# One long row per partition for the weight stream in DRAM

## The diff under test

The array `stream` is now one matrix of 128 rows. A row holds all columns of one partition and a gap of 512 bytes, 1,204,736 bytes in all, and each load reads its columns out of every row. Within a load, the rows began 16,896 bytes apart before (16 KB and the gap) for the large loads.

```diff
-CUTS = [0, PAIR // 2, *LOAD_AT[1:TAIL], *TAIL_AT]
...
             def fetch(lo, hi):
 
                 at = place(lo)
-                first = P * (lo + GAP * CUTS.index(lo))
-                rows_of = a["stream"][first:first + P * (hi - lo + GAP)].rearrange("(p n) -> p n", p=P)
-                return sp.dma_start(w[:, at:at + hi - lo], rows_of[:, 0:hi - lo])
+                return sp.dma_start(w[:, at:at + hi - lo], a["stream"][:, lo:hi])
...
-    "stream": (P * (CUTS[-1] + GAP * (len(CUTS) - 1)),),
+    "stream": (P, CHUNK_AT[-1] + GAP),
...
-        "stream": np.concatenate([np.pad(columns[:, lo:hi], ((0, 0), (0, GAP))).reshape(-1) for lo, hi in zip(CUTS, CUTS[1:])]),
+        "stream": np.pad(columns, ((0, 0), (0, GAP))),
```

## The computation

```python
for l in range(DEPTH):                                  # DEPTH = 2
    x = x + 0.5 * swiglu(rmsnorm(x, norm_g[l, 0]), ffn_w_in[l, 0], ffn_w_out[l, 0])
    h = rmsnorm(x, norm_g[l, 1])
    if l % 2 == 0:   # conv module (31 taps) beside a short gated conv (3 taps)
        m, ha, hb = conv_heads_mixer(h, hist_a[e], hist_b[e], mix_w_in[e], ..., mix_w_out[e])
    else:            # causal means over windows of 2/4/8/16 rows, then one 256x256 matrix per group
        m, hp = pool_mixer(h, hist_pool[o], pos0, pool_w[o], pool_b[o], pool_scale[o])
    x = x + m
    x = x + 0.5 * swiglu(rmsnorm(x, norm_g[l, 2]), ffn_w_in[l, 1], ffn_w_out[l, 1])
y = rmsnorm(x, final_norm_g)
```

## Baseline

| | before |
|---|---|
| median of 3 runs | 468.72 us |
| profiled execution, its own time | 470.87 us |
| span of the slowest core (core 7) in it | 468.9 us |
| spans of the 8 cores | 466.1 to 468.9 us |
| TensorE (PE) busy | 371.9 us, 79% |
| VectorE (DVE) / ScalarE (ACT) busy | 62.2 / 68.4 us |
| bytes moved, mean rate | 156.13 MB, 333 GB/s |
| weight queue, packets and bytes | 13,004, 154.95 MB |

### Profiler output for the unedited kernel

The page is one execution under the profiler, slowest core; times in us unless marked ns, Lnnn a source line. Parts: engine busy times, 40 slices in busy tenths (PEclk is TensorE's granted clock), DMA queues, the critical chain, the costliest instruction groups (busy, mean ns, idle before and its releaser), DMA issues.

```text
span 468.9 us, 5899 instructions; the slowest of 8 cores (466.1 to 468.9 us)
## 1 busy us (share of the span) xinstructions
PE 371.9 (79%) x2346; PEld 188.5 (40%) x2346; DVE 62.2 (13%) x199; ACT 68.4 (15%) x187; POOL 15.0 (3%) x26
## 2 busy tenths in 40 slices
PE   3888988999996699997767668767776689666785
PEld 3622335899992343332222222223222433223344
DVE  1300100110258911000000100000000210000001
ACT  2100000200276242011110100000200120000201
POOL 1000000000033300000000000000000000000000
PEclk9999999999998769999998989888988699989999
DMA  8999999999999999999999999999999999999993
GB/s 239 326 341 342 335 345 340 335 341 347 341 345 333 344 350 342 342 338 333 347 330 340 344 351 337 345 347 335 345 345 344 342 338 341 344 351 326 331 336 142
DMA packets 13538, 156.13 MB, mean 333 GB/s; under 512 B 1548, under 2 KB 2444, under 8 KB 4552
## 3 DMA queue, kind: packets, MB, share of 16 engines
q1 hardware_dynamic: 13004, 154.95, 97.1%
q10 hardware_dynamic: 508, 0.80, 0.6%
HBM read 154.85 MB, written 0.91 MB: 332 GB/s over the span
## 4 chain that ended last, share of the span: by engine, by line
DMA 43%; PE 36%; SPq 8%; issue 4%; DVE 3%; ACT 2%; another core or an unknown queue 2%; DVEq 0%; ACTq 0%
DMA w_sb<-stream 43%; PE psum L743 15%; PE psum L715 8%; SPq L392 8%; PE psum L688 6%; ACT hidden_room_sb L553 2%; DVE taps_sum_sb L1076 1%; PE psum L903 1%; PE psum L935 1%; PE psum L663 1%; PE psum L729 0%; DVE taps_sum_sb L1071 0%; PE psum L925 0%; PE psum L812 0%
## 5 line engine op out<-in xcount | busy, mean ns | idle before, releaser
L743 PE MATMUL psum<-w_sb,norm_room_sb 128*64 128x512 f32 (+2 forms) x640 | 143.4, 593 | 38.1 <-DMA w_sb<-stream 32.5
L743 PEld LDWEIGHTS psum<-w_sb,norm_room_sb 128*64 128x64 f32 x640 | 49.5, 146 | 123.4 <-issue 119.2
L743 PE MATMUL psum<-w_sb,hidden_room_sb 128*64 128x512 f32 x176 | 45.4, 658 | 18.6 <-DMA w_sb<-stream 18.6
L688 PE MATMUL psum<-w_sb,norm_room_sb 128*32 128x512 f32 (+1 forms) x576 | 53.8, 522 | 7.2 <-DMA w_sb<-stream 7.2
L715 PE MATMUL psum<-hidden_room_sb,w_sb 128*128 128x96 f32 x352 | 39.7, 275 | 0.0
L715 PEld LDWEIGHTS psum<-hidden_room_sb,w_sb 128*128 128x128 f32 x352 | 39.5, 192 | 0.4 <-issue 0.4
L688 PEld LDWEIGHTS psum<-w_sb,norm_room_sb 128*32 128x32 f32 x576 | 20.6, 110 | 39.1 <-issue 36.5
L743 PEld LDWEIGHTS psum<-w_sb,hidden_room_sb 128*64 128x64 f32 x176 | 14.9, 150 | 47.1 <-issue 46.9
L1138 DVE SCALAR_TENSOR_TENSOR w_sb<-psum,r_sb,norm_room_sb 128x512 f32<-128x512 f32 (+1 forms) x9 | 6.4, 706 | 154.3 <-PE psum L743 104.1
L903 PE MATMUL psum<-w_sb,hidden_room_sb 128*64 128x128 f32 (+2 forms) x182 | 22.0, 377 | 5.4 <-DMA w_sb<-stream 5.4
L663 PE MATMUL psum<-x_room_sb,w_sb 128*128 128x96 f32 x96 | 13.3, 301 | 8.3 <-DVE x_room_sb L963 7.2
(11 more groups left out here) (111 smaller groups left out, 146.1 us busy)
## 6 DMA issues: line engine op xcount, KB each, us to landing
w_sb<-stream SPq DMA_DIRECT2D x70, 2048.0 KB, 49.2
w_sb<-stream SPq DMA_DIRECT2D x13, 512.0 KB, 32.0
x_gains_sb<-x_gains ACTq DMA_DIRECT2D x1, 404.0 KB, 5.6
w_sb<-stream SPq DMA_DIRECT2D x1, 256.0 KB, 16.7
w_sb<-stream SPq DMA_DIRECT2D x2, 128.0 KB, 15.2
new_c<-h_c_sb SPq DMA_DIRECT2D x1, 256.0 KB
new_a<-ext_a_sb SPq DMA_DIRECT2D x1, 220.0 KB
par_sb<-par ACTq DMA_DIRECT2D x1, 192.0 KB, 12.5
```

The source lines that it names most:

```text
L688: mm = pe.matmul(psum[s * GROUP:(s + 1) * GROUP, EARLY_BANK[t] + g, 0:2 * width], xn[:, k, g * GROUP:(g + 1) * GROUP], weights(c, at + 2 * ...
L743: mm = pe.matmul(psum[half_rows(h), b, 0:rhs[h].shape[-1]], lhs[h], rhs[h], start=start, stop=stop)
```

## Expected

The prediction took the weight stream to bound the kernel. To 468.7 us it added 813 packets per engine x 3 ns = 2.4 us, giving 471.1 us; it forecast 471.0 us, between 467.3 and 480.0 us.

## On the chip

About level: a run takes 0.22% less time than it did.

The kernel with one matrix of 128 long rows takes 468.27 us (467.48 to 469.21 us, 20 runs). The kernel before, run beside it 20 times, takes 469.33 us (468.25 to 470.53 us). The ratio is 0.9978 with a 95% interval of 0.9971 to 0.9985: faster by 0.2%, or about 1.1 us. The median lies inside the predicted range of 467.3 to 480.0 us, on the other side of the time before than was forecast.

What follows compares the result with a forecast made beforehand.

Steps and rivals of the forecast that it cites:

- The weight stream bounds the kernel: Whole kernel: weight queue busy for 97.1% of the span, TensorE for 79%; 154.95 MB at about 341 GB/s, near 454 us.
- Bytes, packets, order and waits stay; only addresses move: Weight loads: 86 loads and 13,004 packets unchanged; rows of a load move from 16,896 to 1,204,736 bytes apart.
- A packet from a far row costs about 3 ns more to start: Weight stream: about 813 packets for each of 16 engines, 3 ns more each, adding 2.4 us on the path.
- If the engines themselves hold the rate near 344 GB/s: Weight stream: DMA engines, not far starts, would set the rate, so far rows add nothing to the time.
- The other side: Memory two cores share: rows spread over 154 MB collide less, rate 341 to 344 GB/s, kernel 465 us; faster 0.14.

## Afterwards

### Why the prediction was wrong

The prediction was 471.0 us, slower by 0.5%; slower had a chance of 0.45, within 0.3% one of 0.41, faster one of 0.14. The kernel became faster by 0.2%.

- *The weight stream bounds the kernel.* Right. All eight cores stream the same 154.95 MB each at about 343 GB/s with the queue never empty. With the other seven cores left out, the kernel before took 380.0 us, with TensorE busy for 92% and only 3.0 us of its waits for the stream left at the line that had waited 51.1 us.
- *Bytes, packets, order and waits stay; only addresses move.* Right. The weight queue has 13,004 packets and 154.95 MB in both profiles. Only the durations of the packets were left to change.
- *A packet from a far row costs about 3 ns more to start, 2.4 us in all.* This step failed. No row showed such a cost. It was taken by analogy from the 8 ns that a packet of 4 KB seemed to take over a quarter of a 16 KB one (199 against 191 ns), and that says what short rows cost, not far ones. The 8 ns were misread too: they came from the rate between 420 and 456 us, and packets of 4 KB began only at 442 us. In the records of core 7 those of this window took 196 ns, and the 16 KB packets ahead of them took 782 ns there, above their mean of 768 on this core. With one core alone the 16 KB packets took 619.4 ns in the mean with far rows and 619.3 ns with near ones: the term measured 0.1 ns in place of 3 ns.
- *If the engines themselves hold the rate near 344 GB/s, as the even rate of all stages suggests, nothing is added.* They don't hold it. A core alone reached 428 GB/s with the same engines and packets. An even rate fits a shared limit as well, as all cores stream through all stages. The trace of before had the sign: the shortest 16 KB packets took 611 ns, the mean one 765 ns.
- *The other side: far rows collide less in the memory that cores share.* This direction came true, and its size was too large by a factor of three to four: 465 us, a gain of 3.7 us, was given, and 1.1 us was measured.

The main cause of the outcome: the stream runs at the rate that eight cores streaming together get, 343 GB/s each, and not at what the engines or a far start would allow. A 16 KB packet took 765 ns in the mean with eight cores and 619 ns with one, so about 146 ns of it are due to the others. A far start adds nothing that can be measured, and the bytes stayed; that is why the time moved by 0.2% only. That the shared thing is the memory is the likely reading and was not isolated.

What far rows do change is how this waiting is spread. From the profile of before to that of the changed kernel the 99th percentile fell from 1,546 to 1,362 ns, the median rose from 633 to 678 ns, and the mean packet took 761.4 instead of 764.8 ns. 560 packets for each engine make 1.9 us between the two profiled executions; when both kernels were run again on another chip, the same count gave 1.0 us, and the medians 0.8 us. Over all eight profiled executions on eight cores a longer mean packet goes with a longer time, from 761.4 ns and 468.7 us to 776.0 ns and 480.1 us, with one pair out of order by 0.2 us; this holds across the chips too. The tail doesn't decide: on a further chip a far layout with a pitch larger by 8,192 bytes had a shorter tail than near rows 25,088 bytes apart (1,386 against 1,452 ns), nearly the same mean (773.0 and 772.6 ns), and took 477.24 against 476.03 us. Rows 16,384 bytes apart cost 0.5%, the largest difference among the layouts.

What stays open is why far rows wait a little less. The kernel of the change gained 0.2% both times it was run, most likely on two chips. With a pitch larger by 8,192 bytes the far layout gained 0.4% on the chip of the second time and lost 0.2% on another, on which the change itself was not run. Distance as such therefore isn't shown to be the cause, and the remainder of the pitch to 16 KB isn't either: near rows with the remainder of the change were at 0.9993 (0.9978 to 1.0009), which leaves room for no gain and for the whole of it. That the addresses meet in the memory in another way is argued from the packets and was not isolated. Where the matrix as a whole comes to lie in DRAM may matter as well and was not tried.

### What to carry to other kernels

Before costing a change of layout, compare the shortest packet of a size with the mean one. Here they were 611 and 765 ns with the queue never empty, and one core alone showed that the engines weren't the bound. A cost of "a start for each packet" has to be seen with one core alone before it enters the sum. Where, as here, all cores already share the whole rate, moving rows about in DRAM is worth some tenths of a per cent in either direction (pitches from 16,384 to 1,212,928 bytes gave ratios from 0.9959 to 1.005), and a result on one chip doesn't settle its sign. Moving fewer bytes is the next thing to try; no run here did.

### What the runs showed of the hardware

- A core that streams alone got 428 GB/s, and each of eight got 343 GB/s, with the same program. The kernel took 380.0 us alone and 469 to 476 us on eight cores.
- Far rows cost a core alone nothing that can be measured: 1,204,736 bytes apart 619.4 ns for a packet of 16 KB, 16,896 bytes apart 619.3 ns (one run each, on two chips).
- Far rows changed the spread of the 16 KB packets on all eight cores: the 99th percentile was 1,361 to 1,386 ns in four profiles with far rows and 1,452 to 1,546 ns in four with near ones.
- The kernel before had medians of 469.33, 472.19 and 476.13 us in three sets of runs, the last two on different chips: a spread of 1.4%, six times the effect studied here. Against itself on one chip it came out at 1.0011.
